# Prompt attention: the causal mask added by VectorE in PSUM instead of by TensorE products

### Which function is being tuned?

```python
def fox_attend(q, k, v, dq, dk, q_pos, k_pos):        # blocks of 128 queries
    s = jnp.einsum('bqhd,bkhd->bhqk', qb, k, preferred_element_type=jnp.float32) * scale
    s = s + jnp.transpose(dqb, (0, 2, 1))[..., None] - dk_t
    mask = k_pos[None, :] <= qpb[:, None]
    s = jnp.where(mask, s, -jnp.inf)
    p = jax.nn.softmax(s, axis=-1)
    return jnp.einsum('bhqk,bkhd->bqhd', p.astype(v.dtype), v)
```

### What was edited?

The product of the identity and the mask at the end of each score tile is gone, and the product with the key biases ends the accumulation. VectorE, when a tile's scores are ready, adds the bf16 mask to the tile's last 128 columns in PSUM, drains, and then takes the maximum as before. There are 64 such tiles.

```diff
@@ VectorE
                             at, n = score_span(a, gg)
+                            own_block = psum[:, at + n - P:at + n]
                             dve.wait_ge(scores_ready, 16 * g + a + 1)
+                            v.tensor_add(own_block, own_block, causal_neg[:, :])
+                            dve.drain()
                             v.tensor_reduce(nmax[:, a % 2:a % 2 + 1], psum[:, at:at + n], axis=AX, op=ALU.max,
                                             negate=True).then_inc(max_ready, 1)
@@ TensorE
                             mm(out, q_hi[j][:, queries], k_parts[j][:, c:e], start=True, stop=False)
-                            last = mm(out, q_pick[j][:, queries], k_bias[j][:, c:e], start=False, stop=(e < n))
-                        last = mm(psum[:, at + n - P:at + n], ident_b[:, :], causal_neg[:, :], start=False, stop=True)
+                            last = mm(out, q_pick[j][:, queries], k_bias[j][:, c:e], start=False, stop=True)
                         last.then_inc(scores_ready, 1)
```

### Where does the old version spend its time?

How to read it: one execution, slowest core, us unless ns; L and a number is a source line. 1 busy time by engine, 2 the same in 40 slices (tenths; PEclk the granted TensorE clock), 3 DMA queues, 4 the chain that set the end, 5 groups by cost and what they waited for, 6 DMA issues and landing times.

```text
span 1891.5 us, 36083 instructions
## 1 busy us (share of the span) xinstructions
PE 1818.4 (96%) x14184; PEld 1644.3 (87%) x14184; DVE 1047.8 (55%) x1719; ACT 783.0 (41%) x1353; POOL 243.7 (13%) x384
## 2 busy tenths in 40 slices
PE   4999999899999999999999999999999999999997
PEld 2778878667888888888888779999999999999996
DVE  4654353563554553311123456768685968595967
ACT  5555444442433333111112335555545454545453
POOL 2231120142111112110110151000000020000001
PEclk9999999999999999999999999999999999999999
DMA  8121112694121113433333533332433363333334
GB/s 297 34 48 47 25 47 80 210 366 143 32 61 52 51 34 102 132 111 114 100 101 125 164 121 112 90 104 77 110 90 90 90 151 90 105 91 96 91 89 95
DMA packets 225700, 197.23 MB, mean 104 GB/s; under 512 B 11929, under 2 KB 198602, under 8 KB 224522
## 3 DMA queue, kind: packets, MB, share of 16 engines
q1 hardware_dynamic: 205776, 138.77, 25.2%
q0 software_dynamic: 16880, 50.61, 9.3%
q10 hardware_dynamic: 2890, 5.73, 0.8%
HBM read 176.01 MB, written 19.06 MB: 103 GB/s over the span
## 4 chain that ended last, share of the span: by engine, by line
PE 88%; DVE 3%; ACT 2%; DMA 2%; issue 2%; POOL 1%; PEld 1%; SPq 1%; ACTq 0%; DVEq 0%; POOLq 0%; PEldq 0%
PE psum L286 26%; PE psum L2630 20%; PE psum L2641 17%; PE psum L2509 5%; PE psum L2557 3%; PE psum L2248 2%; PE psum L2309 2%; PE psum L2235 2%; PE psum L2303 1%; PE psum L2482 1%; PE psum L2210 1%; DMA w_raw<-in_w_out 1%; PE psum L2211 1%; PE psum L2428 1%; DMA mix<-in_x_prompt 1%
## 5 line engine op out<-in xcount | busy, mean ns | idle before, releaser
L2630 PE MATMUL psum<-h_hi,region_r 128*128 128x272 f32 x2048 | 344.1, 288 | 0.0
L2641 PE MATMUL psum<-region_r 128*128 128x272 f32 x2688 | 339.5, 288 | 0.7 <-DVE region_r L2000 0.4
L2641 PEld LDWEIGHTS psum<-region_r 128*128 128x128 f32 x2688 | 338.0, 188 | 1.5 <-DVE region_r L2000 0.7
L1957 DVE TENSOR_TENSOR region_r<-region,region_r 128x512 fp32r<-128x512 f32 x352 | 242.4, 691 | 151.5 <-ACT region_r L1344 149.2
L2630 PEld LDWEIGHTS psum<-h_hi,region_r 128*128 128x128 f32 x2048 | 291.4, 188 | 0.3 <-DVE region_r L1957 0.2
L1344 ACT ACTIVATE region_r<-region 128x512 fp32r<-128x512 f32 x352 | 220.5, 628 | 169.6 <-PE psum L2641 139.5
L286 PE MATMUL psum<-h_hi,w_hi 128*128 128x288 f32 (+1 forms) x1056 | 239.1, 335 | 1.9 <-issue 1.1
L286 PE MATMUL psum<-h_hi,w_lo 128*128 128x288 f32 (+1 forms) x1056 | 233.8, 330 | 0.0
L286 PE MATMUL psum<-h_lo,w_hi 128*128 128x288 f32 (+1 forms) x1056 | 233.6, 330 | 0.0
L2630 PE MATMUL psum<-h_lo,region_r 128*128 128x272 f32 x1024 | 211.9, 288 | 0.0
L286 PEld LDWEIGHTS psum<-h_hi,w_hi 128*128 128x128 f32 x1056 | 158.9, 188 | 26.2 <-issue 11.1
(11 more groups left out here) (394 smaller groups left out, 2504.9 us busy)
## 6 DMA issues: line engine op xcount, KB each, us to landing
region<-in_w_mlp_up SPq DMA_DIRECT2D x64, 512.0 KB, 5.4
region<-in_w_mlp_down SPq DMA_DIRECT2D x64, 512.0 KB, 5.0
w_raw<-in_w_in SPq DMA_DIRECT2D x44, 512.0 KB, 3.8
work<-in_ada_w POOLq DMA_DIRECT2D x32, 512.0 KB, 4.4
work<-in_cache_v POOLq DMA_DIRECT2D x44, 256.0 KB, 5.4
work<-in_ada_w SPq DMA_DIRECT2D x8, 1024.0 KB, 18.5
key_room<-in_cache_k SPq DMA_DIRECT2D x32, 256.0 KB, 5.3
work<-in_cache_k SPq DMA_DIRECT2D x32, 256.0 KB, 5.4
```

What stands on the lines that cost most here:

```text
L1957: v.tensor_sub(ring_lo[n % RING], weight_of(n), ring_hi[n % RING].bitcast(F32)).then_inc(mw_lo, 1)
L2630: last = mm(outs[half], w[n % RING][:, k, :], m[:, 4 * part + k, at:at + H], start=(part == 0 and k == 0 and w is ring_hi and m is h_hi), ...
L2641: done = mm(job_bank(FIRST_BANK[q] + i), w[n % RING][:, k, :], m[k][:, at, :], start=(k == 0 and w is ring_hi and m is high), stop=(k == 3 ...
```

### How fast was the old version?

| | |
|---|---|
| time, median of 3 runs (lowest to highest) | 1891.57 us (1891.28 to 1892.64) |
| profiled execution: its time, its span | 1892.99 us, 1891.5 us |
| TensorE matmul busy | 1818.4 us, 96% of the span |
| VectorE busy | 1047.8 us, 55% |
| ScalarE busy | 783.0 us, 41% |
| chain that ended last: TensorE's share | 88% |
| granted TensorE clock, mean | 0.993 |

### Faster or slower?

Run time went up by 0.69%.

The changed kernel takes 1905.35 us (median; 1903.93 to 1907.58 us) against 1892.11 us of the kernel before in the same series: the ratio is 1.0069, with a 95% interval from 1.0057 to 1.0081. It is slower by 13.2 us (10.8 to 15.3 us).

The account below looks back on a forecast made before the run. The prediction took TensorE's chain of waits as the bound, with almost no VectorE slack; 0.28 us a pair net of removed products, over 32 pairs, added 9 us, giving 1900.5 us, range 1894 to 1908 us.

Parts of the forecast that it names:

- these two ways: VectorE's late reciprocal and copy delay TensorE's value products, some 0.15 to 0.2 us; late maximum delays ScalarE, another 0.1 to 0.2 us.
- the price of one addition: On VectorE ahead of each tile's maximum: 0.35 us with drain, estimated from 0.287 us for the nearest same-shape instruction.
- 0.28 us a pair: Expected loss per pair of score tiles through both delays to TensorE, net of the removed products.
- 32 x 0.28 = 9 us: Total loss: four head groups of eight pairs, each losing 0.28 us, with nothing giving it back.
- two separate handovers: VectorE's late copy to the value products, and late maximum through ScalarE's copies to the transposes; together 0.28 us a pair.
- the prediction's chain along TensorE: Where the change acts, the chain of waits was said to run along TensorE, one mask product worth 0.07 us.
- 4.5 us for TensorE's mask products: On TensorE, removing 64 mask products at 0.07 us each gains at most 4.5 us.

### Why was the prediction right in its direction and too small?

**The main cause.** The 64 additions on VectorE, 0.36 us each with the drain behind them, lie ahead of results that both other engines wait for, and VectorE had almost no slack for them. With the additions put in and TensorE's 64 products kept, the kernel took 1905.18 us, as long as the changed kernel's 1905.35 us, against 1892.26 us of the kernel before in that series: the additions alone are the 13 us.

**Right: slower, and by these two ways.** The prediction said that VectorE's late reciprocal and copy would hold up TensorE's value products, and VectorE's late maximum ScalarE's exponential and copies. The waits say so: in the stage TensorE waited 5.3 us for the reciprocals (0.5 us before), and its transposes waited 9.5 us for copies of the two engines (6.3 us before). With the addition on the even tiles alone it waited 4.3 us for reciprocals, with the addition on the odd tiles alone only 1.2 us. On VectorE's side it was the reciprocal and not the copy: the value products waited 2.0 us for VectorE's copy before and after.

**Right: the price of one addition.** The estimate was 0.35 us with the drain; the maximum now starts 0.36 us after the addition does. The Trainium skill, "VectorE: DVE Perf Modes", section "The TRN2 errata — SBUF-src ops pay a fixed extra latency per instruction", gives (N + 151) / 0.96 ns for an fp32 tensor_tensor and says that it was measured at 512 and 2,048 columns; for 128 columns that makes an estimate of 291 ns. The trace agrees, with a mean of 291 ns for the addition, whose mask is bf16 and whose scores lie in PSUM.

**Mis-sized: 0.28 us a pair, taken from one pair.** The step of the prediction that was too small is "32 x 0.28 = 9 us": the chain of waits was read as TensorE's in one pair, of 640 and 768 keys, and that pair stood for all. There it was right: the step from the value products ahead of that pair to those behind it grew from 4.20 to 4.51 us. Over all 28 such steps the growth was 9.1 us, 0.33 us each, without the 1.3 us that a lower clock cost in the profiled run; in the third group the seven steps grew by 0.28, 0.52, 0.36, 0.31, 0.23, 0.25 and 0.22 us. The steps of short tiles lose more because there the chain no longer runs along TensorE but in a loop that has both additions in it: VectorE's product of a pair's values with the reciprocals, addition, maximum, reciprocal, copy, addition, maximum; ScalarE's exponential and its copy of the reciprocals that TensorE has spread; and VectorE's product again. In the third group the chain of waits after has no TensorE in it from 249.4 to 272.8 us, from the opening through the tiles of 640 keys; before the change TensorE was back at the tiles of 384 keys. At 640 keys the loop goes round in 4.37 us, of which 0.73 us are the two additions with their drains, where product followed product after 332.33 - 328.45 = 3.88 us before; by that sum (an estimate) the loop needed 3.64 us without them and had 0.24 us of slack. Moving ScalarE's copy of the reciprocals ahead of the exponential, which cuts the loop, brought the changed kernel from 1905.35 to 1899.88 us and took some 5.0 of the 6.4 us away that the steps up to 640 keys had lost; the same move was worth 0.8 us of these steps in the kernel before.

**Not one loop alone.** The loop with 0.24 us of slack does not price the halves: one addition of 0.36 us should then cost 0.12 us a pair. With the addition on the even tiles alone VectorE's products of that pair lay 4.12 us apart, on the odd tiles alone 4.18 us, which is 0.24 and 0.30 us more than before, and the two kernels lost 8.7 and 4.7 us, as much together as the change. With half of the additions the chain of waits had TensorE in it again from the tiles of 512 keys on (fourth group, at 333.51 and 332.82 us), and the waits above point to the two separate handovers that the prediction had named. As far as the chains show, the loop sets the pace up to 640 keys only where both additions are in.

**Left out: the opening of each group.** The prediction counted pairs only. The first two tiles of a group stand between a split of weights and the copies of V on VectorE, and 0.75 us of additions there went straight to TensorE in the second group; with the third tile's addition it makes the 1.12 us by which that opening grew. The openings cost 3.3 us over the four groups, 0.83 us each where the prediction had 0.28 us for the pair that lies there. In the third group the chain of waits ran along VectorE and ScalarE in the opening already before the change, so the prediction's chain along TensorE did not hold there. Steps and openings make 12.4 us; with the 1.3 us of lower clock these are the 13.8 us by which the stage grew in the profiled run.

**Mis-sized on the other side: 4.5 us for TensorE's mask products.** The chain of waits gave each product 0.07 us, and all 64 were credited at most 4.5 us. Without any mask the kernel took 1891.52 us, 0.7 us less than before (2.5 us less to 0.9 us more). A product's place in the chain was not its price: ScalarE's copy, on which the next transposes depend, ended about as the product did (332.57 us against the transposes' start at 332.69 us). Without the products TensorE waits there instead: its waits for these copies grew from 2.8 to 4.5 us.

**Open.** The move of ScalarE's copy of the reciprocals ahead of the exponential also brings its copy of the transposed probabilities forward. How much of the 5.0 us goes by VectorE's product, which needs the reciprocals, and how much by that other copy, was not separated. Nor did a run take the drain out and keep the addition, so its price is an estimate (last section).

### What carries over to other kernels?

Before moving work from a busy engine to an idle one, look at what stands behind it in the idle engine's program order, and whether those instructions close a loop with a third engine: a share of 55% busy did not tell that one addition of 0.36 us on every second tile would already cost 5 to 9 us. Price such a move at the smallest and at the largest tile, and at the opening of the loop, not at one pair in the middle. And what a short instruction takes in the chain is only the most that its removal can bring; look for the second wait that ends just behind it.

### What did the runs show of the hardware?

Two VectorE instructions in a row of which the second does not need the first overlap in these traces, and behind an explicit drain they do not: at 640 and 768 keys the product (0.29 us) is followed by the addition after 344.88 - 344.67 = 0.21 us, 0.08 us before the product's recorded end, and the addition by the maximum behind the drain after 0.36 us. By the difference the drain costs about 0.15 us a tile, 64 x 0.15 = 9.6 us of VectorE's time; this is an estimate, since the second pair also differs in that the maximum needs the addition. The Trainium skill, "VectorE: DVE Perf Modes", section "The DRAIN you can't avoid", has the next instruction wait until the pipe is empty after every operation, and adds that one that is not held starts earlier. The trace shows such an earlier start in the 0.21 us.

TensorE's granted clock at the opening of the first group differs between the profiled runs. It was back at 1.00 in all of them by 108 us. In the kernel before it was 0.65 from 96 to 100 us and 0.92 in the next 4 us. In the run after it was 0.58, then 0.50 and 0.64 up to 108 us, that is the lower of the two levels (1.2 and 2.4 GHz) for much of the time. Ahead of the fall at about 96.6 us TensorE had stood idle for 2.29 us, until 95.61 us. In the second group of that run the clock fell to 0.50 once more, from about 178.6 to 182 us, after TensorE had been busy for 0.97 of the 2 us from 176 us on; in the kernel before and in the run with both masks it stayed at 1.00 there. In the run with both masks the clock was back at 1.00 by 100 us, and steps 1 to 4 of the first group took 15.13 us against 16.21 us, those of the second 15.12 us against 15.36 us: about 1.3 us of the profiled difference is clock, not VectorE.
